# The three-term product of a dense tile issued weight by weight across its blocks, instead of block by block

**Profiler page.** The page is one execution under the profiler, slowest core; times in us unless marked ns, Lnnn a source line. Parts: engine busy times, 40 slices in busy tenths (PEclk is TensorE's granted clock), DMA queues, the critical chain, the costliest instruction groups (busy, mean ns, idle before and its releaser), DMA issues.

```text
span 2515.1 us, 36712 instructions
## 1 busy us (share of the span) xinstructions
PE 2451.3 (97%) x16183; PEld 2334.9 (93%) x16183; DVE 912.0 (36%) x1725; ACT 584.6 (23%) x902; POOL 564.7 (22%) x490
## 2 busy tenths in 40 slices
PE   7999998899999999999999999999999999999998
PEld 5997887689999999999998999998999999999998
DVE  5376743564221222222216331546022222222226
ACT  5122324334111111111114212225111111111112
POOL 3220201113221212221212432123222122212210
PEclk9999999999999999999999999999999999999999
DMA  9424243931221221322221688211111111111111
GB/s 318 155 66 143 87 146 110 323 110 60 75 84 61 91 84 51 101 84 68 84 68 67 209 297 295 76 35 36 50 51 51 34 51 51 51 34 51 51 34 70
DMA packets 163964, 249.10 MB, mean 99 GB/s; under 512 B 6164, under 2 KB 150825, under 8 KB 162526
## 3 DMA queue, kind: packets, MB, share of 16 engines
q1 hardware_dynamic: 150762, 179.29, 21.8%
q0 software_dynamic: 4784, 63.31, 7.3%
q10 hardware_dynamic: 8260, 4.15, 0.6%
HBM read 228.04 MB, written 62.54 MB: 116 GB/s over the span
## 4 chain that ended last, share of the span: by engine, by line
PE 75%; DVE 2%; DMA 2%; ACT 1%; issue 0%; POOL 0%; SPq 0%; ACTq 0%; DVEq 0%
PE ps L2412 66%; PE ps L2511 3%; PE ps L2468 3%; DMA w_raw<-in_o_w_in 2%; PE ps L2646 1%; DVE x L1589 1%; PE ps L2534 0%; DMA cache_v<-in_cache_b_kv 0%; PE ps L2681 0%; PE ps L2837 0%; DVE nt L1628 0%; PE ps L2654 0%; POOL w_lo L2221 0%; DVE tmp L2034 0%; PE ps L2855 0%
## 5 line engine op out<-in xcount | busy, mean ns | idle before, releaser
L2412 PE MATMUL ps<-h_hi,w_hi 128*128 128x352 f32 x2976 | 974.8, 328 | 6.1 <-ACT tmp L1177 2.9
L2412 PE MATMUL ps<-h_lo,w_hi 128*128 128x352 f32 x2976 | 955.5, 321 | 0.0
L2412 PE MATMUL ps<-h_hi,w_lo 128*128 128x352 f32 x2976 | 955.4, 321 | 0.0
L2221 POOL TENSOR_TENSOR w_lo<-w_raw,w_hi 128x512 fp32r<-128x512 f32 x372 | 480.4, 1321 | 1634.7 <-ACT w_hi L1172 1626.3
L2412 PEld LDWEIGHTS ps<-h_hi,w_hi 128*128 128x128 f32 x2976 | 560.0, 188 | 29.3 <-issue 25.6
L2412 PEld LDWEIGHTS ps<-h_lo,w_hi 128*128 128x128 f32 x2976 | 561.0, 189 | 0.1
L2412 PEld LDWEIGHTS ps<-h_hi,w_lo 128*128 128x128 f32 x2976 | 559.5, 188 | 0.0
L1681 DVE SCALAR_TENSOR_TENSOR x<-ps,mod,x 128x704 f32<-128x704 f32 (+1 forms) x384 | 270.5, 746 | 271.4 <-PE ps L2412 271.4
L2412 PE MATMUL ps<-mid_hi,w_hi 128*128 128x352 f32 x1104 | 358.8, 325 | 3.3 <-DVE acc_s L1682 2.0
L2412 PE MATMUL ps<-mid_lo,w_hi 128*128 128x352 f32 x1104 | 354.5, 321 | 0.0
L2412 PE MATMUL ps<-mid_hi,w_lo 128*128 128x352 f32 x1104 | 354.3, 321 | 0.0
(11 more groups left out here) (349 smaller groups left out, 1964.2 us busy)
## 6 DMA issues: line engine op xcount, KB each, us to landing
w_raw<-in_ada_w SPq DMA_DIRECT2D x48, 1024.0 KB, 6.4
w_raw<-in_ffn_w_gate_up SPq DMA_DIRECT2D x44, 1024.0 KB, 5.1
out_kv_sample<-in_cache_b_kv POOLq DMA_DIRECT2D x8, 4088.0 KB, 22.4
w_raw<-in_ffn_w_down SPq DMA_DIRECT2D x22, 1024.0 KB, 5.0
w_raw<-in_e_w_in SPq DMA_DIRECT2D x11, 1024.0 KB, 5.5
w_raw<-in_o_w_in SPq DMA_DIRECT2D x10, 1024.0 KB, 17.8
cache<-in_cache_b_kv SPq DMA_DIRECT2D x16, 512.0 KB, 6.3
out_kv_sample<-in_cache_b_kv POOLq DMA_DIRECT2D x8, 1016.0 KB, 9.9
```

The costliest lines, as they stand in the source:

```text
L2221: pool.tensor_tensor(w_lo[raw_of[u].slot][:, c], w_raw[raw_of[u].slot][:, c], w_hi[u % 2].bitcast(F32)[:, c], ALU.subtract)\
L2412: mm = pe.matmul(big(t)[:, b, 0:BLK], wt, xt[:, k, b * BLK:b * BLK + BLK], start=(k == 0 and n == 0), stop=(k == K - 1 and n == 2))
```

**Timings so far.**

| what | value |
|---|---|
| time, median of 3 runs | 2516.95 us (2515.2 to 2519.7) |
| the profiled execution | 2516.95 us, span 2515.1 us |
| mean granted TensorE clock | 0.994 |
| PE busy | 2451.3 us (97%), 16183 matmuls |
| PEld busy | 2334.9 us (93%), 16183 weight loads |
| DVE / ACT / POOL busy | 912.0 / 584.6 / 564.7 us |
| chain that ended last | PE 75%, of it line 2412 66% |

**Task.**

```python
def _trunk(x, c, P, a_bufs, kv_bufs, c_bufs):
...
    for layer in range(DEPTH):
        mod = (cs @ P['ada_w'][layer] + P['ada_b'][layer]).reshape(N, 6, 1, D_MODEL)
        h = _rmsnorm(x, P['norm_mix_g'][layer]) * (1 + mod[:, 1]) + mod[:, 0]
        if layer % 2 == 0:
...
            mix, a_new, kv_new = _even_mixer(h, P, e, None if a_bufs is None else a_bufs[e],
...
        else:
...
            mix, c_new, v_new = _odd_mixer(h, P, oi, None if c_bufs is None else c_bufs[oi])
...
        x = x + mod[:, 2] * mix
        h = _rmsnorm(x, P['norm_ffn_g'][layer]) * (1 + mod[:, 4]) + mod[:, 3]
        gu = h @ P['ffn_w_gate_up'][layer]
        x = x + mod[:, 5] * ((jax.nn.silu(gu[..., :FFN_HIDDEN]) * gu[..., FFN_HIDDEN:]) @ P['ffn_w_down'][layer])
    y = _rmsnorm(x, P['final_norm_g'])
```

**Patch.** The two inner loops of `dense_tile` change places. Within a k tile, the x_hi w_hi products of all three blocks are issued first, then the three x_lo w_hi products, then the three x_hi w_lo products. The set of matmuls, their operands and the semaphores are the same.

```diff
@@ -2407,8 +2407,8 @@
                 if not only:
                     big_slot(t)
                 for k in range(K) if only is None else (only,):
-                    for b in range(3):
-                        for n, (wt, xt) in enumerate(((w(w_hi_s, k), x_hi), (w(w_hi_s, k), x_lo), (w(w_lo_s, k), x_hi))):
+                    for n, (wt, xt) in enumerate(((w(w_hi_s, k), x_hi), (w(w_hi_s, k), x_lo), (w(w_lo_s, k), x_hi))):
+                        for b in range(3):
                             mm = pe.matmul(big(t)[:, b, 0:BLK], wt, xt[:, k, b * BLK:b * BLK + BLK],
                                            start=(k == 0 and n == 0), stop=(k == K - 1 and n == 2))
                 if only in (None, K - 1):
```

**Predicted.** The prediction took TensorE, streaming the helper's 12240 matmuls without a gap, to bound the kernel. Nothing removed and 1.3 us added for bank changes took 2517.0 us to 2518.3 us, range 2511 to 2533 us.

**Outcome.** New time over old: 1.012, so slower.

The changed kernel takes 2550.5 us (median of 5, 2546.3 to 2556.1) against 2519.7 us for the kernel before on the same chip (median of 5, 2515.2 to 2524.9): ratio 1.012, 95% interval 1.0105 to 1.0136. It is slower by 30.8 us. 2518.3 us had been forecast.

A forecast was written before the change was run, and what follows sets the result against it.

The forecast's parts named there:

- What bounds the kernel: Tile helper: TensorE issues 12240 matmuls gaplessly at 158.9 ns, 1945 us of the 2515 us span; 12.2 us per ns.
- No gain from repeated weights: Tile helper: weight loads stay and lie under the matmul before, so weight order leaves the pitch alone; removed 0 us.
- The cost of changing banks: Tile helper: 0.11 ns for each of 12240 matmuls, 1.3 us; at the full 1.1 ns, 13.5 us and 2530.5 us.
- The discount for busy neighbours: First unit's extra 1.1 ns put mostly down to neighbours, so only a tenth carried as bank cost: 1.3 us.
- the first unit of the kernel: Sign for a bank cost: 18 matmuls from 68.23 to 71.11 us, blocks innermost, 160.0 ns each, 1.1 above the helper.
- 27 matmuls of the last unit: Near the end, other order: 4.36 us, 161.5 ns each beside busy VectorE and ScalarE, taken as sign that neighbours slow matmuls.

**Why the prediction was wrong.**

**The main cause.** The matmuls of the helper `dense_tile` became slower by 2.7 ns each, 12240 times, because the change reorders where their moving operands start within 256 bytes of SBUF. The blocks are 1408 bytes long, so blocks 0, 1 and 2 of a k tile start at alternating places, 128 bytes apart within 256, written 0 and 1 here. Before, each block was read three times in a row; now the place moves at nearly every matmul. Shown by runs: with only the order of the moving blocks changed (the weights follow the order of before, and the banks, shown to cost nothing, that of the change), the kernel took 2552.7 us, all of the loss; with the blocks read at a step of 1280 bytes, where the three blocks of a k tile start alike, the two orders took 2525.4 and 2525.3 us; with the starts of the change, but block 1 always read from x_lo and the others from x_hi, it took 2550.0 us.

**What bounds the kernel: right.** The prediction said that TensorE issues the helper's matmuls without a gap and that each nanosecond of pitch is worth 12.2 us. The measured 30.8 us come from the pitch: in the same 100 us at the full granted clock there are 620 matmuls instead of 631.

**No gain from repeated weights: right.** The prediction held that weight loads are not saved and that their order takes nothing off the pitch. After the change all 16183 loads are there, still of 188 or 189 ns. A kernel that loads w_hi six times in a row and then w_lo three times, with the blocks read as before, took 2518.2 us, ratio 0.9992 (0.9982 to 1.0001).

**The cost of changing banks: it measured nothing.** It was the only cost that the prediction considered, and it carried 1.3 us for it. A kernel that writes to another PSUM bank at every matmul, with the reads of before, took 2519.5 us, ratio 1.000; one that holds the bank for three matmuls, with the reads of the change, took 2551.2 us.

**The cost left out: this is the step that failed.** The change also puts the reads of the moving blocks in another order, and the prediction had no term for that; it weighed what the change does to the weights and to the banks, and took the rest as free. This order is worth 2.7 ns of pitch, 33.3 us in the helper's matmuls, of which shorter gaps in the same line give about 4 us back. So the two errors are not one number that was too small: a term for banks stood in the sum and measured nothing, and the term that measured all of the loss did not stand there.

**The discount for busy neighbours had no ground.** The prediction saw the first unit of the kernel, whose loops have the blocks innermost, at 160.0 ns, 1.1 ns above the helper. It put that down mostly to busy neighbours, because 27 matmuls of the last unit showed 161.5 ns in the other order beside a busy VectorE and ScalarE, and carried a tenth of it. The first unit pointed the right way, but that was partly luck: even whole, 1.1 ns is less than half of what was measured, and that unit reads in an order of its own (for each k tile of x_hi four sweeps over the three blocks, two for each of two output tiles, and x_lo later). Within each sweep its starts move at every block, 0 1 0 or 1 0 1, as in the changed helper, and still its pitch is 160.0 ns and not 161.7 ns. The neighbours do not explain the 161.5 ns. Those 27 matmuls stand in a run of 36, which no experiment edits. In the chain of waits of the kernel before, and of the kernel with the order of before at the step of 1280 bytes, it reads:

```profile
2486.16 6.01 PE ps L2511 x36
```

```profile
2492.51 5.93 PE ps L2511 x36
```

From start to start, without the first and the last distance, that is 161.5 ns in the first and 159.2 ns in the second, with the same code and the same addresses. The neighbours are as busy in both: over these matmuls VectorE is busy 72% and ScalarE 55% of the time in the first, 74% and 55% in the second, at a granted clock of 1.00.

After the change the 27 matmuls again take 4.36 us. PE's timeline of the kernel after:

```profile
2518.25 0.33 PE L2511 MATMUL ps<-mid_hi,w_hi 128*128 128x352 f32 x1
...
2522.61 0.32 PE L2511 MATMUL ps<-mid_hi,w_hi 128*128 128x352 f32 x1
```

**What was missed in the rows.** Matmuls of one form are not of one pitch. Before the change the distances already ran from 155 to 163 ns in a pattern that returned every six matmuls, which is every two blocks; a mean of 158.9 ns hides it. In the helper the pattern goes with the order of the reads, and the change altered just that order.

**What the notes state of this.** The Trainium skill, page "TensorE: Matmul & The Clock Gate", section "Back-to-back issue gap", gives N / 2.4 + 2.5 ns as the gap of a single matmul in isolation, which for N = 352 is an estimate of 149.2 ns, the same for either order. It says too that in a stream of weight loads and matmuls both set the spacing, and that such a stream runs closer than the formula at large N. Here, at N = 352, the stream runs wider than the formula: 158.9 and 161.9 ns. The Trainium skill, page "SBUF — State Buffer", section "Operand start alignment", says that an SBUF operand must start at a multiple of its element size. All starts here do, as they lie multiples of 128 bytes apart in float32 tensors; that is a rule on what may be read, and the pitches of 158.9 and 161.9 ns show that among permitted starts the sequence still sets the speed.

**What stays open.** In the helper the sequence of starts within 256 bytes decides, but the cost is no simple price per move. Counted around a k tile, the start moves once in nine matmuls at the step of 1280 bytes (159.5 and 159.6 ns over the whole line), three times before (159.0 ns) and seven times after (161.7 ns). Only places 128 bytes apart were tried. And the starts are not all that counts. The loop of line 2511 runs four times in each kernel, and each time it opens with 78 matmuls whose starts go 0 0 0 1 1 1 over and over. The last of the four in the chain of waits, first in the kernel before and then in the kernel after, with the code of that loop untouched:

```profile
2469.45 12.39 PE ps L2511 x78
```

```profile
2500.44 12.48 PE ps L2511 x78
```

The first settles on distances of 161 162 155 161 155 159 ns, a mean of 158.9; the second on 159 161 161 160 157 162 ns, a mean of 160.0. In the kernel before, this opening keeps the first pace in two of its four runs and the second in the other two; in four of the nine kernels of this case one of the four goes at 161.1 ns. So one sequence of starts can settle at more than one pace and keep it for 70 matmuls. No run shows what chooses the pace, what in the chip makes the difference, or whether the steady weight loads beside the matmuls take part in it.

**What to carry to other kernels.**

Where TensorE streams without gaps, reordering matmuls of the same work can cost over 1% although no wait, load or byte is added, so compare the pitch (matmuls in a window at full clock), not the busy sums of groups. Before changing loops over blocks, work out at which bytes the moving operands start: here 352 float32 columns put neighbouring blocks at alternating places within 256 bytes, and reading one block for all its products before the next was faster by 1.2%. Before a forecast, list every sequence that a swap of loops changes (banks, weights, moving reads) and give each a term or a reason for none. A few matmuls of another loop are weak ground for such a term, upwards or downwards: the 36 matmuls of one untouched loop took 161.5 ns each in one kernel and 159.2 ns in another beside equally busy engines.

**What the runs showed of the hardware.**

- In `dense_tile`, a stream of 352-column float32r matmuls with a weight load each, the distance from start to start varies by place in a k tile between about 155 and 168 ns, in a pattern that goes with the starts of the moving operands, at a granted clock of 1.00. Runs with other banks, other weights or the other tensor at the same starts repeat it: the mean at each of the 18 places agrees within 1 ns, and so does the pitch (159.0 to 159.1 ns in the order of before, 161.7 ns in that of the change).
- Writing to another PSUM bank at every matmul costs nothing against every third (2519.5 us and 2520.1 us). Loading weights that are in the array already costs what new ones cost (2518.2 us).
- Starts that differ by multiples of 256 bytes are alike to within 1 ns per matmul (two orders at a step of 1280 bytes: 2525.4 and 2525.3 us).
- The starts do not settle the pace alone: one untouched loop of 78 matmuls, with starts at 0 0 0 1 1 1 throughout, ran at 158.9 ns in the kernel before and at 160.0 ns in the kernel after.
